# A one-core decoder step: cached pages compressed in the first front, and 24 expert rows summed on another engine

## The chip, the cores and the metric

The program runs on one core of a Trainium2 chip as one launch. Its time is device microseconds of that core. The core has TensorE (PE, matrix products; its weight loads are shown as PEld), VectorE (DVE), ScalarE (ACT), GpSimd (POOL, which here only issues gathers) and SyncE (SP, which issues most other transfers), and 16 DMA engines that all queues share.

## The reference

One layer of a hybrid decoder, with shared weights, for a prompt of 512 tokens and for 8 samples that each add one token to a past of 512. With D = 2048 and everything in float32:

```
h = rms_norm(x);  z = h @ w_in        # retention q/k/v/gate, sparse-attention q/k/v, memory q, merge gates
A = retention(z)                      # 4 heads, a state of 128 x 256 per head, chunks of 128 tokens
B = sparse_attention(z)               # compressed blocks, chosen blocks, a window; the samples read cached pages
C = cross_attention(z, memory)        # 256 memory tokens, 4 heads; the samples read a cached memory
x += (sum over c of gate_c * (branch_c @ w_branch[c])) @ w_out
h = rms_norm(x);  x += peer(h)        # 8 heads x 16 chosen experts per token
compress(rows): blocks of 32 rows + pos_emb, einsum('bnlgd,lde->bnge', blocks, w)
peer(h): the 128 best experts of a token by product keys; u = peer_u[eid];
         w = softmax(score) * gelu(h . u);  sum over the 128 of w * peer_v[eid]
```

`compress` turns every 32 rows of keys (and of values) into one row, by 32 products with matrices of 128x128. For the samples the rows come from a paged pool: each sample has 4 pages of 128 rows, each page with two heads of 128. In `peer`, 128 tokens at a time need 128 rows of 2048 from `peer_u` and as many from `peer_v`: one gather brings one chosen row for each of the 128 tokens, 1 MB. The prompt has four such tiles of tokens (0 to 3), the samples one small tile.

## The kernel before, in words

**Sections.** The program is a series of stages (`stage_*`), each with a program for every engine. TensorE, ScalarE, VectorE and SP meet at the end of each stage (`meet`, L156 to L158): each drains and waits until all four have arrived, so a stage lasts as long as its slowest engine, SP's waits among them. POOL does not meet; it runs through its list of gathers as fast as its semaphores let it.

**Two fronts.** `front` (L2436) runs attention, projections, residual and the routing queries for one group: first group A (tokens 0 to 255, tiles 0 and 1), then group B (tokens 256 to 511, tiles 2 and 3, and the 8 samples). Inside a front the order is: norm, projection, retention (`stage_retention`, L654; in the second front also `stage_retention_sample`, L1208, which loads the samples' states, updates and stores them), the swish gate (`stage_retention_gate`), a merge (`stage_merge`), the gates, the sparse attention's projection and rows, the compress stages, block choice (`stage_nsa_pick`), attention (`stage_nsa_attend`), the samples' attention over cached pages (`sample_nsa`: scores, softmax, values), a merge, memory attention (`sample_memory`, with `ms` for cached scores and `mv` for cached values), a merge, the output projection (`po`), residual (`stage_residual`, L1949), norm, and the projection to routing queries (`pq`). Weights of the projections and merges come through a ring of four slots of 1 MB (`WeightRing`) that SP fills ahead.

**Compress.** `stage_compress` (L842) loads pages (128 KB each, four in flight, one per page number of a sample), lets TensorE turn each (two transposes of 128x128), lets VectorE copy the turned page into `kc`, and then does 32 products over all columns collected, with weights that ScalarE's queue loads in eight chunks of 256 KB, two in flight. A column is one block of 32 rows. The first group's two stages (keys, values) have 16 columns of their own and one for the position bias. The second group's four stages have 4 samples each, 128 columns; two of them also have the group's own 16.

**The first group's experts run behind the second front.** After front A, `stage_first_scores` starts POOL's gathers for tiles 0 and 1: 128 rows of `peer_u` for each tile, then 128 of `peer_v` for each. VectorE consumes them during front B: `first_group_stream` (L2183) is a generator that yields after each row; a `dot_row` multiplies a gathered row with `hx` and sums it to one number per token, an `add_row` adds a gathered row times its weight to `hx`. How many rows VectorE does in which stage is written out by hand: `Group.bg` (L253 ff.) takes so many steps, and `trunk` gives the lists:

```
pace = dict(norm=4, first=[...], project=(2, 2, 1, 1), merge=(5, 2), small=1, retention=2, states=2, attend=2,
            compress=1, cached=(13, 10, 7, 5), memory=(18, 16))
```

`project` is used by all projections of front B, the output projection and `pq` too. What the stream has not done when front B ends is done at the start of the last experts (`left = 4 * PICKS - G.done`).

**Slots.** Gathers go into a ring of five slots of 1 MB (`RING`, `plan_picks`, L2028). Row number k uses slot k mod 5, and POOL waits for the row five before it to be used (`pick.free`) ahead of each gather, strictly in this order. The last experts have a ring of eleven: the same five slots and six more (`more`). Their first five gathers wait, by `before=`, until the first ring's last rows have been used.

**Last experts.** `stage_last_experts` (L2239) routes tile 2 in four pieces on VectorE with the leftover rows between them, then routes tile 3 and the samples while it takes the dot products of tiles 2 and 3 (the u phase), then sums `peer_v`: of every eight rows VectorE adds five and TensorE three (the v phase). TensorE sums a row by a product with a diagonal matrix: ScalarE writes the identity scaled by each token's weight (`wdiag`), TensorE multiplies it with the row, 4 x 512 columns, into PSUM. VectorE adds PSUM to the result at the end. The load of the residual rows (`x1`, 2 MB) is issued by SP at the start of the stage, and the store of tile 1's result by POOL between the first gathers.

**Waits of SP.** In the second front's `stage_retention` SP stores the retention state and waits for it (L677 ff.); in `stage_residual` SP stores the sum for each tile and waits for all. Both waits end before SP meets the others.

## Time and profile before

| | |
|---|---|
| median of 3 runs | 5473.07 us (5466.39 to 5487.82) |
| the profiled execution | 5492.68 us, of which the span is 5490.9 us |
| granted TensorE clock, mean of the span | 0.776 of full speed |
| instructions | 39210 |
| busy: TensorE (PE) | 3581.6 us (65%) |
| busy: VectorE | 2954.2 us (54%) |
| busy: POOL | 1899.5 us (35%) |
| busy: ScalarE | 370.4 us (7%) |
| read from HBM | 1502.70 MB, 278 GB/s over the span |
| gathers (queue q0) | 1094.78 MB |

No engine is busy throughout: the two fronts are TensorE's for the most part, the time after about 3909 us VectorE's and the DMA's. A stage's window in the table of windows starts and ends where the engines meet. In the timeline a row begins with the start in us and the length of a run of equal instructions, and ends with the idle time before it and what released it.

### The profile page before, as it was taken

What the parts mean: (1) busy time and instruction counts of PE and PEld (TensorE: products, weight loads), DVE (VectorE), ACT (ScalarE), POOL (GpSimd) and SP (SyncE); (2) the same over time, 40 slices, a digit from 0 to 9 for tenths busy, and PEclk for the clock granted to TensorE, in tenths of its full rate; (3) what the DMA queues carried; (4) which work ended last, traced back from release to release, by engine and by line L of the source; (5) the groups of instructions that cost most, each with busy time, mean ns of one, the idle gap of its engine ahead of it and who ended that gap; (6) DMA issues with size and microseconds to landing.
All of it is one profiled execution on the core that took longest, in us unless ns stands there. A gap on an engine that the chain in (4) does not pass through costs nothing. (4 is left out here: it accounts for less than half of the span.)

```text
span 5490.9 us, 39210 instructions
## 1 busy us (share of the span) xinstructions
PE 3581.6 (65%) x14876; PEld 2846.3 (52%) x14876; DVE 2954.2 (54%) x3778; ACT 370.4 (7%) x907; POOL 1899.5 (35%) x1048
## 2 busy tenths in 40 slices
PE   7889968989878698644558869974400000266666
PEld 6778867878766587533457759864300000122222
DVE  1120222110169655555844665555799999865554
ACT  1010102010010000000200010000000000000000
POOL 0000000000014443232433633533558677766654
PEclk9999969999988598755757975987755555577888
DMA  4434432434459798775667988996779998989998
GB/s 144 147 110 153 133 98 82 148 127 172 138 187 344 285 368 317 284 283 212 241 263 288 387 318 335 362 393 245 293 293 421 387 409 332 419 362 422 422 422 360
DMA packets 404413, 1524.36 MB, mean 278 GB/s; under 512 B 41394, under 2 KB 102162, under 8 KB 267546
## 3 DMA queue, kind: packets, MB, share of 16 engines
q0 software_dynamic: 150336, 1094.78, 49.3%
q1 hardware_dynamic: 215618, 410.26, 21.7%
q10 hardware_dynamic: 38272, 16.82, 1.1%
q8 instruction: 118, 1.93, 0.1%
q14 instruction: 69, 0.57, 0.0%
HBM read 1502.70 MB, written 23.23 MB: 278 GB/s over the span
## 5 line engine op out<-in xcount | busy, mean ns | idle before, releaser
L2042 POOL DMA_INDIRECT ring<-in_peer_u,eid x256 | 450.0, 1758 | 2456.8 <-DVE gate L2128 1610.4
L2042 POOL DMA_INDIRECT ring<-in_peer_v,eid x256 | 518.7, 2026 | 644.4 <-DVE hx L2052 569.9
L1899 PE MATMUL m_psg<-hT,W 128*128 128x256 f32 (+1 forms) x3072 | 687.6, 386 | 28.2 <-DVEq L158 18.0
L1899 PEld LDWEIGHTS m_psg<-hT,W 128*128 128x128 f32 x3072 | 589.4, 192 | 123.4 <-DVEq L158 20.0
L2052 DVE SCALAR_TENSOR_TENSOR hx<-ring,dots,hx 128x2048 f32<-128x2048 f32 x256 | 601.5, 2350 | 93.2 <-DMA ring<-in_peer_v,eid 77.2
L2047 DVE SCALAR_TENSOR_TENSOR ring<-ring,hx 128x2048 f32<-128x2048 f32 x256 | 577.0, 2285 | 54.6 <-DMA ring<-in_peer_u,eid 31.2
L470 PE MATMUL pr_ps<-hT,W 128*128 128x256 f32 (+1 forms) x1536 | 343.3, 386 | 3.7 <-DVEq L158 3.7
L2042 POOL DMA_INDIRECT ex_more<-in_peer_u,ex_eid x138 | 283.9, 2057 | 124.0 <-DVE ex_more L2047 83.8
L470 PEld LDWEIGHTS pr_ps<-hT,W 128*128 128x128 f32 x1536 | 295.2, 192 | 50.3 <-DVEq L158 4.1
L2047 DVE SCALAR_TENSOR_TENSOR ex_more<-ex_more,h 128x2048 f32<-128x2048 f32 x138 | 308.9, 2286 | 11.0 <-DMA ex_more<-in_peer_u,ex_eid 10.5
L2310 PE MATMUL ex_ps<-ex_more,ex_wdiag 128*128 128x512 f32 x408 | 221.2, 705 | 122.8 <-DMA ex_more<-in_peer_v,ex_eid 118.8
L470 PE MATMUL pn_ps<-hT,W 128*128 128x256 f32 (+1 forms) x1280 | 288.7, 387 | 3.9 <-SPq L158 3.5
L2294 PE MATMUL ex_ps<-base,ex_ef 8*128 8x8 f32 x1 | 0.3, 269 | 435.5 <-DVE ex_gate L2128 435.5
L2052 DVE SCALAR_TENSOR_TENSOR ex_x<-ex_more,ex_dots,ex_x 128x2048 f32<-128x2048 f32 x87 | 204.6, 2351 | 124.0 <-DMA ex_more<-in_peer_v,ex_eid 114.7
L470 PEld LDWEIGHTS pn_ps<-hT,W 128*128 128x128 f32 x1280 | 246.0, 192 | 42.7 <-SPq L158 3.6
L1937 DVE TENSOR_TENSOR m_sg<-m_sg,m_psu 128x256 f32<-128x256 f32 (+1 forms) x64 | 27.2, 425 | 446.2 <-PE m_psu L1899 442.3
L2047 DVE SCALAR_TENSOR_TENSOR ring<-ring,h 128x2048 f32<-128x2048 f32 x118 | 264.1, 2285 | 3.6 <-DMA ring<-in_peer_u,ex_eid 3.4
L2042 POOL DMA_INDIRECT ex_more<-in_peer_v,ex_eid x138 | 207.7, 1505 | 167.5 <-PE ex_ps L2310 98.5
L470 PE MATMUL po_ps<-mT,W 128*128 128x256 f32 (+1 forms) x1024 | 238.1, 397 | 32.1 <-DMA W<-in_w_out 17.8
L2310 PE MATMUL ex_ps<-ring,ex_wdiag 128*128 128x512 f32 x360 | 185.5, 675 | 106.0 <-DMA ring<-in_peer_v,ex_eid 106.0
L2042 POOL DMA_INDIRECT ring<-in_peer_u,ex_eid x118 | 227.0, 1924 | 51.5 <-issue 35.7
L2136 PE MATMUL ex_ps<-sk,qT 64*128 64x128 f32 (+1 forms) x96 | 9.2, 367 | 355.2 <-DVE ex_gate L2102 354.7
(499 smaller groups left out, 5130.4 us busy)
## 6 DMA issues: line engine op xcount, KB each, us to landing
W<-in_w_in SPq DMA_DIRECT2D x200, 1024.0 KB, 5.2
W<-in_w_branch SPq DMA_DIRECT2D x48, 1024.0 KB, 7.5
W<-in_w_out SPq DMA_DIRECT2D x32, 1024.0 KB, 5.1
W<-in_w_mem_kv SPq DMA_DIRECT2D x16, 1024.0 KB, 5.0
W<-in_peer_wq SPq DMA_DIRECT2D x16, 1024.0 KB, 5.1
ms_keys<-in_cache_mem_k SPq DMA_DIRECT2D x8, 1024.0 KB, 11.8
mv_vals<-in_cache_mem_v SPq DMA_DIRECT2D x8, 1024.0 KB, 15.6
na_x<-in_x_prompt SPq DMA_DIRECT2D x4, 1024.0 KB, 7.0
```

The source lines that it names most:

```text
L470: last = nc.tensor.matmul(ps[:, b, 0:C], n.W.slot(base + 4 * i + kq)[:, k, b * P:(b + 1) * P], src[:, 4 * kq + k, 0:C], start=(kq == 0 and ...
L1899: last = nc.tensor.matmul(out[:, b, 0:C], n.W.slot(unit)[:, k, b * P:(b + 1) * P], rows[:, k0 + k, 0:C], start=(first and k == 0), stop=(f ...
L1937: nc.vector.tensor_tensor(sg[:, b, :], sg[:, b, :], ps_u[:, b, 0:C], ALU.mult)
L2042: nc.gpsimd.indirect_dma_start(pick.row, None, table, bass.IndirectOffsetOnAxis(ids, 0)).then_inc(pick.landed[0], 16)
L2047: nc.vector.scalar_tensor_tensor(pick.row, pick.row, 1.0, h, ALU.mult, ALU.mult, accum_out=out).then_inc(pick.used[0], 1)
L2052: nc.vector.scalar_tensor_tensor(x, pick.row, weight, x, ALU.mult, ALU.add).then_inc(pick.used[0], 1)
L2136: last = nc.tensor.matmul(out[0:rows, a * PH + h, :], qT[64 * a:64 * a + 64, h, c0:c0 + rows], sk[64 * a:64 * a + 64, h, :], start=True, s ...
L2294: nc.tensor.transpose(ps_t[:, 0, :], router.ef[0:NS, :], n.ident[0:NS, 0:NS])
L2310: last = nc.tensor.matmul(ps[:, pick.tile % 2, c * 512:(c + 1) * 512], wdiag[:, i // ON_PE % 2, i % ON_PE, :], pick.row[:, c * 512:(c + 1) ...
```

## The change

First, the first front's two compress stages take the cached pages of all 8 samples as well (32 pages each, 273 columns: 16 own, 256 of the samples, one of the bias). `kc` then lies in the gather ring, which front A doesn't use. The second front has two compress stages in place of four, without pages and with 16 columns. The results `cks` and `cvt` are kept from one front to the other.

Second, the last 24 rows of the first group's `peer_v` sums (of tile 1) leave the stream. In the last experts ScalarE writes 24 scaled identities into `wleft`, which lies in the space of `x1`; TensorE waits for each row and sums it into PSUM, between the scores of tile 3 and those of the samples; VectorE adds the sum to `hx` after the first piece of tile 3's routing and its dot products. The load of `x1` waits until TensorE has summed, and the store of tile 1's result moves from POOL's queue to SP's.

Third, smaller parts: the wait for the retention state's store moves one stage on, that for the residual's store moves into the next norm, ahead of VectorE's first overwriting; the norm writes its squares into the tile that it keeps; the residual's tiles are freed before `pq`; the cached memory values are loaded two deep in place of four; `more` becomes separate tiles; and the paces change.

```
 def stage_norm(...):
+                squares = sq[0:rows, :] if keep is None else keep[0:rows, i, :]
+                if keep is not None and i == 0:
+                    dve.wait_ge(n.x1_stored, 16 * (2 if G.index == 0 else 5))
 def stage_retention(...):                                  # SP
-                sp.dma_start(p_ret..., n.state[:, :, :]).then_inc(stored, 16)
-                sp.wait_ge(stored, 16)
+                sp.dma_start(p_ret..., n.state[:, :, :]).then_inc(n.ret_stored, 16)
 def stage_retention_sample(...):                           # SP, at its end
+            sp.wait_ge(n.ret_stored, 16)
-def stage_compress(nc, tag, n, G, m, Z, pool, pos, w, dst, samples, first, pace=0):
+def stage_compress(nc, tag, n, G, m, Z, pool, pos, w, dst, samples, first, pace=0, room=None):
-        kc = sb("kc", [P, COLS * CMP])
+        kc = sb("kc", [P, COLS * CMP]) if room is None else room[:, 0:COLS * CMP]
-    SLOTS = 4                                              # stage_cached_values: now an argument, 2 for "mv"
 def stage_residual(...):                                   # SP
-                sp.dma_start(dram[...], x[0:rows, t, :]).then_inc(stored, 16)
-            sp.wait_ge(stored, 16 * len(tiles))
+                sp.dma_start(dram[...], x[0:rows, t, :]).then_inc(n.x1_stored, 16)
 def first_group_stream(nc, n):
         for pick in v_picks[0][t]:
-            add_row(nc, dve, pick, n.dots[:, t, pick.k:pick.k + 1], n.hx[:, t, :])
-            yield "row"
+            if t == 0 or pick.k < PICKS - LEFT:
+                add_row(nc, dve, pick, n.dots[:, t, pick.k:pick.k + 1], n.hx[:, t, :])
+                yield "row"
 def stage_last_experts(...):
+        left = n.first_picks[1][0][1][PICKS - LEFT:]
+        wleft = x1[:, :, :].rearrange("p a d -> p (a d)")[:, 0:LEFT * P].rearrange("p (i q) -> p i q", q=P)
-                    if t == 2 and pick.k == RING + MORE:   # POOL
-                        nc.gpsimd.dma_start(y_prompt[P:2 * P, :], n.hx[:, 1, :]).then_inc(n.stored, 16)
             for j in range(3):                             # TensorE
                 if j:
-                    pe.wait_ge(shifted, j)
+                    pe.wait_ge(taken, j)
                 key_scores(nc, ps_s, qT, j * P, P if j < 2 else NS, n.sk).then_inc(scored, 1)
+                if j == 1:
+                    pe.wait_ge(left_ready, 1)
+                    for i, pick in enumerate(left):
+                        pe.wait_ge(*pick.landed)
+                        for c in range(4):
+                            last = nc.tensor.matmul(ps[:, 1, c * 512:(c + 1) * 512], wleft[:, i, :], pick.row[:, c * 512:(c + 1) * 512],
+                                                    start=(i == 0), stop=(i == LEFT - 1))
+                        last.then_inc(pick.used[0], 1)
+                    pe.drain().then_inc(left_summed, 1)
+            for i, pick in enumerate(left):                # ScalarE, first thing
+                last = nc.scalar.activation(wleft[:, i, :], n.ident, ACT.Copy, scale=n.dots[:, 1, pick.k:pick.k + 1])
+            last.then_inc(left_ready, 1)
-            left = 4 * PICKS - G.done                      # VectorE
+            rest = 4 * PICKS - LEFT - G.done
             for piece in range(PIECES):
                 route(0, piece, P, eid[:, 0, :])
-                G.bg(left * (piece + 1) // PIECES - left * piece // PIECES)
+                G.bg(rest * (piece + 1) // PIECES - rest * piece // PIECES)
             for piece in range(PIECES):
+                if piece == 1:
+                    dve.wait_ge(left_summed, 1)
+                    nc.vector.tensor_tensor(n.hx[:, 1, :], n.hx[:, 1, :], ps[:, 1, :], ALU.add)
+                    dve.drain().then_inc(left_added, 1)
                 route(1, piece, P, eid[:, 1, :])
                 dots_of(2, piece)
             sp.dma_start(onehot[:, :], n.c["onehot"]).then_inc(onehot_loaded, 16)
+            sp.wait_ge(left_summed, 1)                     # SP; the loads of x1 follow
+            sp.wait_ge(left_added, 1)
+            sp.dma_start(y_prompt[P:2 * P, :], n.hx[:, 1, :]).then_inc(n.last_stored, 16)
 def front(...):
-                    if G.samples:
-                        stage_compress(nc, tag("c" + name), n, G, m, None, *args, range(4), False, pace=pace["compress"])
-                        stage_compress(nc, tag("d" + name), n, G, m, Zkv, *args, range(4, 8), False, pace=pace["compress"])
+                    if second:
+                        stage_compress(nc, tag("c" + name), n, G, m, Zkv, *args, [], False, pace=pace["compress"])
                     else:
-                        stage_compress(nc, tag("c" + name), n, G, m, Zkv, *args, [], True)
+                        stage_compress(nc, tag("c" + name), n, G, m, Zkv, *args, range(NS), True,
+                                       room=n.ring[:, :, :].rearrange("p r d -> p (r d)"))
 def trunk(...):
-        pace = dict(..., project=(2, 2, 1, 1), ..., small=1, retention=2, states=2, attend=2,
-                    compress=1, cached=(13, 10, 7, 5), memory=(18, 16))
+        pace = dict(..., project=(2, 2, 1, 1), ..., small=2, retention=2, states=3, attend=2,
+                    compress=4, cached=(14, 11, 7, 6), memory=(19, 17), plain=(2, 2, 2, 1))
```

`plain` is the pace of the output projection and `pq`; the other projections keep `project`.

## Rows read from the trace of the kernel before

**Rows 1.** The page's slices: what the DMA moved in 40 equal parts of the span.
```profile
GB/s 144 147 110 153 133 98 82 148 127 172 138 187 344 285 368 317 284 283 212 241 263 288 387 318 335 362 393 245 293 293 421 387 409 332 419 362 422 422 422 360
```

**Rows 2.** Windows: us, busy (xcount) of PE, PEld, DVE, ACT, POOL, PEclk, DMA share, GB/s.
```profile
751.60:797.50 45.90, 30.26 (x130) 28.72 (x130) 1.16 (x6) 1.23 (x2) 0.00 (x0) 0.51 0.32 93
1800.40:1874.10 73.70, 59.45 (x204) 48.70 (x204) 51.36 (x75) 2.67 (x10) 35.31 (x16) 0.52 0.86 310
1874.10:1902.50 28.40, 8.11 (x16) 4.87 (x16) 24.77 (x28) 7.58 (x13) 2.81 (x3) 0.50 0.53 194
2292.60:2552.20 259.60, 102.55 (x384) 79.19 (x384) 130.91 (x166) 1.24 (x2) 64.81 (x48) 0.55 0.73 273
2553.70:2583.00 29.30, 6.58 (x32) 6.47 (x32) 18.75 (x50) 1.70 (x2) 3.44 (x3) 0.51 0.29 101
2930.70:2937.30 6.60, 0.00 (x0) 0.00 (x0) 4.53 (x5) 1.70 (x2) 3.52 (x2) 0.50 0.12 17
3354.60:3415.10 60.50, 54.74 (x256) 54.69 (x256) 37.84 (x17) 0.00 (x0) 22.76 (x16) 0.50 1.00 403
3614.70:3760.50 145.80, 127.37 (x512) 104.69 (x512) 56.43 (x24) 6.07 (x16) 28.22 (x25) 0.91 0.83 322
3909.40:4081.60 172.20, 5.63 (x64) 5.25 (x64) 163.41 (x256) 1.59 (x2) 91.97 (x42) 0.53 0.66 263
4081.60:4796.00 714.40, 31.10 (x66) 12.72 (x67) 687.17 (x940) 1.90 (x3) 532.60 (x271) 0.50 0.95 393
```

**Rows 3.** Groups by line, VectorE's stream: a compress stage (2368.8:2429.4), then 3909.4:4081.6.
```profile
L2047 DVE SCALAR_TENSOR_TENSOR ring<-ring,hx 128x2048 f32<-128x2048 f32 x12 | 27.2, 2283 | 0.1
...
L2052 DVE SCALAR_TENSOR_TENSOR hx<-ring,dots,hx 128x2048 f32<-128x2048 f32 x46 | 108.1, 2351 | 4.5 <-issue 0.4
```

**Rows 4.** Timeline of VectorE: in the samples' retention, then in the last experts.
```profile
1852.13 1.41 DVE L1312 SCALAR_TENSOR_TENSOR rs_new<-rs_st,rs_psk 128x256 f32<-128x256 f32 x4 [10.46 <-DMA rs_st<-in_state_ret]
...
3924.03 26.79 DVE L2052 SCALAR_TENSOR_TENSOR hx<-ring,dots,hx 128x2048 f32<-128x2048 f32 x11
```

**Rows 5.** Timeline of compress stages: first front's products, second front's page issues and products.
```profile
759.92 3.68 PE L903 MATMUL ck_ps<-ck_kc,ck_w 128*128 128x17 f32 x16 [1.10 <-DMA ck_w<-in_cmp_w_k]
...
2370.22 18.61 SPq L874 DMA_DIRECT2D dk_page<-in_cache_cmp_k  x8
...
2419.42 4.29 PE L903 MATMUL dk_ps<-dk_kc,dk_w 128*128 128x144 f32 x16 [8.46 <-DMA dk_w<-in_cmp_w_k]
```

**Rows 6.** DMA issues in the second front's compress stages: KB each, median us to landing.
```profile
dk_page<-in_cache_cmp_k SPq DMA_DIRECT2D x2, 128.0 KB, 2.1
...
ck_w<-in_cmp_w_k ACTq DMA_DIRECT2D x2, 256.0 KB, 22.3
```

**Rows 7.** Waits of SP: first front's residual (1420:1449), second front's retention (1737:1875).
```profile
SPq L158 <- DMA x_after_attention<-x: 3.8, 1, 3.8
...
SPq L158 <- DMA out_p_ret<-state: 16.0, 1, 16.0
```

**Rows 8.** The page's DMA issues: loads of the cached memory, keys and values.
```profile
ms_keys<-in_cache_mem_k SPq DMA_DIRECT2D x8, 1024.0 KB, 11.8
mv_vals<-in_cache_mem_v SPq DMA_DIRECT2D x8, 1024.0 KB, 15.6
```

**Rows 9.** Timeline of TensorE in the memory scores: two samples in a row.
```profile
3275.40 3.65 PE L1366 MATMUL ms_pst<-base,ms_keys 128*128 128x128 f32 x16 [14.58 <-DMA ms_keys<-in_cache_mem_k]
...
3285.53 3.65 PE L1366 MATMUL ms_pst<-base,ms_keys 128*128 128x128 f32 x16
```

**Rows 10.** DMA issues of gathers in the window 3926:3937.
```profile
ring<-in_peer_v,eid POOLq DMA_INDIRECT x4, 6.9
```

**Rows 11.** Windows in the last experts where TensorE multiplies without a gap.
```profile
4782.90:4824.10 41.20, 41.20 (x48) 15.76 (x48) 13.78 (x12) 0.00 (x0) 6.57 (x7) 0.50 0.79 314
...
4870.30:4877.30 7.00, 7.00 (x17) 2.85 (x15) 4.70 (x2) 0.80 (x2) 5.78 (x5) 1.00 1.03 427
```

**Rows 12.** Timeline of POOL: the second group's first gather.
```profile
4079.85 2.48 POOL L2042 DMA_INDIRECT ring<-in_peer_u,ex_eid  x1 [7.64 <-DVE hx L2052]
```

More of the change, by code:

```diff
@@ L44 @@
 MORE = 6
+LEFT = 24
 SLOTS_W = 4
@@ L340, in stage_norm @@
         xt = sb("x", [P, 2, D]) if held is None else held
[L341 removed]
+        sq = sb("sq", [P, D]) if keep is None else None
+        st = sb("st", [P, len(tiles), 3])
         ps = es.enter_context(nc.psum_tensor(tag + "_ps", [P, 2, 4, 512], F32))
@@ L364, in _ @@
                     act.wait_ge(loaded[i % 2], 16 * (i // 2 + 1))
-                nc.scalar.activation(sq[0:rows, :], xt[0:rows, i % slots, :], ACT.Square, accum_out=st[0:rows, i, 0:1])
+                squares = sq[0:rows, :] if keep is None else keep[0:rows, i, :]
+                nc.scalar.activation(squares, xt[0:rows, i % slots, :], ACT.Square, accum_out=st[0:rows, i, 0:1])
                 act.drain()
@@ L1462, in _, with stage_cached_values @@
                 nc.vector.tensor_copy(new_weight, s_[:, keys:total])
-def stage_cached_values(nc, tag, n, G, pt, units, dblocks, npg, loads, load, acc, add, pace=0):
+def stage_cached_values(nc, tag, n, G, pt, units, dblocks, npg, loads, load, acc, add, SLOTS=4, pace=0):
     rows = pt.shape[2]
@@ L1712, in sample_memory @@
         stage_row_softmax(nc, "mf", n, rows, st, 2, pt)
-        stage_cached_values(nc, "mv", n, G, pt, MH, 2, 2, 1, cached(n.i["cache_mem_v"][0]), acc[:, :, :], False, pace=pace[1])
+        stage_cached_values(nc, "mv", n, G, pt, MH, 2, 2, 1, cached(n.i["cache_mem_v"][0]), acc[:, :, :], False, SLOTS=2, pace=pace[1])
         for d in range(2):
@@ L2254, in stage_last_experts @@
         s0 = sb("s0", [P, 2 * PH, PK])
-        more = sb("more", [P, MORE, D])
-        ring = Ring([n.ring[:, s, :] for s in range(RING)] + [more[:, s, :] for s in range(MORE)], n.last_landed, n.last_used,
+        more = [sb(f"more{s}", [P, D]) for s in range(MORE)]
+        ring = Ring([n.ring[:, s, :] for s in range(RING)] + [m[:, :] for m in more], n.last_landed, n.last_used,
                     before=[(n.used[s], -(-(4 * PICKS - s) // RING)) for s in range(RING)])
@@ L2499, in front @@
             if G.samples:
-                sample_nsa(nc, n, G, Zq, cks, cvs, svrows, grow, oT, pace["cached"])
+                sample_nsa(nc, n, G, Zq, n.cks, cvs, svrows, grow, oT, pace["cached"])
                 stage_first_gelu(nc, n, G)
@@ L2577, in trunk @@
         y_prompt, y_sample = o["y_prompt"][0], o["y_sample"].rearrange("b o d -> (b o) d")
-        pace = dict(norm=4, first=[(4, 0, 0, 0), (1, 1, 2, 1)] + 4 * [(2, 2, 1, 1)], project=(2, 2, 1, 1), merge=(5, 2), small=1, retention=2, states=2, attend=2,
-                    compress=1, cached=(13, 10, 7, 5), memory=(18, 16))
+        pace = dict(norm=4, first=[(4, 0, 0, 0), (1, 1, 2, 1)] + 4 * [(2, 2, 1, 1)], project=(2, 2, 1, 1), merge=(5, 2), small=2, retention=2, states=3, attend=2,
+                    compress=4, cached=(14, 11, 7, 6), memory=(19, 17), plain=(2, 2, 2, 1))
         with ExitStack() as attention:
```

35 lines of the change are left out of this document (19 added, 16 removed).

## Prediction, made before the changed kernel was run

> **What bounds the kernel now.** I read the slices of the page first, then the span cut at the points where the engines meet (a stage ends when SP, TensorE, ScalarE and VectorE have all arrived), then, stage by stage, who arrived last and what it had waited for. The slices show three regimes: a first front without gathers, where the DMA moves 80 to 170 GB/s; a second front in which the gathers of the first group's experts run beside it; and from about 3900 us the last experts, at some 420 GB/s, the most that any slice shows [rows 1]. In the stage windows the reader is to see that the second front pays for cached pages four times in 259.6 us, though TensorE is busy for 102.55 of them, while the first front's two compress stages take 45.9 us [rows 2]. In the last experts the first 172.2 us are VectorE (163.41 busy): 46 leftover sums and four routing pieces. The next 714.4 us are VectorE too (687.17).
>
> A row of the stream is one gather of 1.05 MB (128 tokens' rows of 8 KB) and one VectorE instruction: 2.28 us in the first table, 2.35 in the second [rows 3], 2.44 there with the pause behind it (11 in 26.79 [rows 4]). The DMA alone needs 1.05 MB / 422 GB/s = 2.49. The last experts still sum 46 rows [rows 3], so the stream has done 466 of 512 before them. Counting the changed pace lists by hand, it will have done 474 of its 488: 14 remain there, and 24 go to TensorE.
>
> **The parts, in microseconds.**
>
> **First front's compress.** Each of its two stages gets 32 pages and 273 columns instead of 17. Four pages are in flight; SP issued its eight pages, four rounds, in 18.61, so 4.65 a round, with stream rows between the evictions [rows 5]. The first group has no stream: a round is then a landing of 2.1 [rows 6], two transposes, the wake-up and the issue, which I put at 3.5. First page after 5, eight rounds 28 (37 at 4.65). Then 32 products: eight of 144 columns took 4.29 at the half clock [rows 5], so 273 columns cost up to 32 x 0.536 x 273/144 = 33, about half of it at the full clock, and weight loads leave a gap of 1.1 per two chunks [rows 5]. I take 24, partly half and partly full. Each stage is 5 + 28 + 24 = 57, both 114, against 45.9: **+68** (+56 to +100).
>
> **Second front's compress.** Four stages become two without pages, each with 16 rows in one go. VectorE needs 16 x 2.4 = 39 per stage. The weights are late: the first chunks landed after 22.3, behind the copies of the cached window [rows 6], and a chunk fetched beside gathers kept TensorE waiting 8.46 [rows 5]. I put the first stage at 58 and the second at 44: 102 against 259.6, **-158** (-180 if VectorE's 39 sets both, -135 if every chunk pair meets the gathers). The 16 rows that these stages no longer hide go elsewhere, below.
>
> **Stores that SP no longer waits out.** SP waited 3.8 for the residual's store in the first group [rows 7]; the later wait on VectorE comes after ScalarE's square, which covers it: **-4**. If that cover were gone it would cost the same 3.8 back. In the second retention SP waited 16.0 for the state [rows 7], of which the last two rows cover some 4.5: -11.6. But the state is now in flight in the next stage, whose loads queue behind it, and that stage gets 24 rows instead of 16. It already stopped VectorE 10.46 for a load [rows 4]; 24 rows of 1.05 MB and 9 MB of states are 34 MB, 80 at 420 GB/s, after a start that is late by 5. I take 87 against 73.7: the pair is **+2** (-8 to +12).
>
> **Rows moved.** VectorE is the last to arrive in the second group's swish gate (28.4) and block choice (29.3) [rows 2]; four rows more each cost 4 x 2.28: **+18**. The gelu stage loses two rows: **-3.5** of 6.6 [rows 2]. One row more in each of three cached stages and in the memory scores starts before TensorE's long chain and stays under it: nothing; were TensorE no longer last there, 2.4 each.
>
> **Memory values with two buffers.** The stage is TensorE's now: 54.74 busy of 60.5, the DMA share 1.00 [rows 2]. Four loads in flight land after 15.6 each; with two buffers, as in the memory scores, after 11.8 [rows 8]. A product takes 54.74/8 = 6.8. With two buffers a load starts when the sample before last is done, so two samples take 11.8 + 6.8 = 18.6 instead of 13.7. Three such pairs add 15; the gathers finish sooner, which the merge behind gets back, some 3: **+12** (0 if the loads keep up, +30 at 15.6 and more).
> The rows speak for the longer wait: in the memory scores, loads two deep came every 10.1, just as fast as TensorE's 10.1 of work asked for them [rows 9], with nothing to spare, and here TensorE asks every 6.8. So I stay with +12.
> The Trainium skill, DMA: Bandwidth & Descriptors, section "Queues, rings and completion order", says that each DMA engine takes its queues in turn, a packet from each that has work. By that a single load would keep its queue's share, this term would be nothing, and the sum 5409.
>
> **Projections at the end.** The output projection gets four rows more, pq two, since the last pace is 2, 2, 2, 1. TensorE is stalled there by weights (127.37 busy of 145.8 [rows 2]): 18.4 for 24 rows, 0.8 a row, somewhat more at the margin: **+5** and **+3** (0 to +12).
>
> **Last experts.** ScalarE's 24 scaled identities run while VectorE routes and cost nothing. VectorE's opening is 172.2 - 46 x 2.44 = 60 of routing; with 14 rows it is 60 + 34 = 94. But a row can only be fetched when a slot of the five-slot ring is free, in order: four of VectorE's 14 rows come after the last routing piece, so all but one of the 24 rows are fetched only from about 86 on, landing 6.9 later [rows 10]. On TensorE a row of four 512-column products takes 3.5 at the full clock (two in 7.00, clock 1.00) and 6.9 at half (six in 41.20, clock 0.50) [rows 11]. So the first is slow and 22 follow at 3.5: 93 + 7 + 77 = 177. The second group's first gathers wait for those very slots, as they wait for VectorE's rows now, at 170.5 into the stage [rows 12]: they start 3.5 later. VectorE does the next routing's first piece meanwhile, but what follows is fed by the DMA: the loads of the residual rows, 2.1 MB, now start here (+5), the store of 1 MB leaves this stretch (-2.5), and the sum is added from PSUM (+2.4). Together **+6** (-5 to +15). The next 528 rows go as before.
>
> **Sum.** 68 - 158 - 4 + 2 + 18 - 3.5 + 12 + 8 + 6 = -51.5. The profiled execution took 5492.7, 0.36% above the median of the three runs, 5473.1; the profile gives 5441, and at the median's level 5421. A difference of 0.5%, 27 us, is about what a measurement of this kernel can tell from none.
>
> **The rivals.** *The sums run at the half clock.* Place: the 23 rows that follow each other. If TensorE stays at 1.2 GHz they take 23 x 6.9 = 159 instead of 84: +75, 5496, slower than before. It decides if rows arrive further apart than TensorE needs. For: TensorE was idle before, and it stayed at 0.50 through 41.2 us of products with eight partitions [rows 11]. Against: these products have 128 partitions, as those that reached 1.00, and gathers come every 2.5. Chance 0.06.
> *The DMA stretches every stage that takes rows*: the values at their upper end (+18), both second compress stages at -135 (+23), the first front at the round of 4.65 (+9 each of two): 5421 + 59 = 5480. For: a share of 1.00 there. Against: the ring holds only five rows. Chance 0.14.
> *Loads keep their share* in the memory values, and the second compress stages are set by VectorE's 39: -12 - 22, 5387. For: the gathers' five slots are often all waiting for VectorE, and then the loads have the DMA to themselves. Against: the share of 1.00. Chance 0.15. The queue-turn rule of the Trainium skill, named above, would bring about the first half of it.
> *The sums do lie under the routing*, as the change says, so that the second group's gathers start at 94: -77, 5344. It would need slots that are free earlier; the ring is strictly in order. Chance 0.03.
> My forecast has 0.62, its own range 5395 to 5450.
>
> **How the numbers follow.** The range takes my forecast's range, the rival of the kept shares and part of the stretched stages: 5375 to 5465. Faster by over 0.5% means below 5446: nearly all of the forecast, the kept shares and the hidden sums, 0.76. Within 0.5%, 5446 to 5500: most of the stretched stages, the half clock and the forecast's edge, 0.2. Slower takes the worst of both together, 0.04.
>
> **What would show it.** The first front's compress stages last 50 to 65 us each, the second's 40 to 60; the state's store is waited for by nobody; the stage behind it lasts 80 to 90; memory values show TensorE waiting for loads; in the last experts VectorE sits idle for some 70 us from about 108 us in, waiting for gathers, while TensorE sums at a clock near 1.00. I am wrong if that idle time is absent, if TensorE's rows take 7 us, or if the first front's pages come at more than 5 us a round.

## The result, and the profile after

The changed kernel took 5495.07 us (5491.6 to 5500.27, five runs) against 5473.07: a ratio of 1.0032 [1.0018, 1.0047]. In a later comparison, with 12 and 22 runs on one chip, it was 1.0024 [1.0011, 1.0036]. So it is a quarter to a third of a per cent slower, inside the 0.5% that the prediction counted as no difference, where a gain of 52 was forecast. Stage by stage, one profile against the other, the changes cancel to +2.5 us: the spans are 5490.9 and 5493.3. Both profiles of the kernel before lie in the upper part of that kernel's own runs, so its median is further from the changed kernel's than its profiles are.

The slices of the changed kernel answer to [rows 1]: the ten slices from the 31st on, which are the last experts', hardly differ.

```profile
GB/s 145 148 111 151 131 116 44 138 123 153 176 115 286 348 315 405 304 283 259 265 233 313 372 340 297 361 405 263 221 294 422 388 409 332 420 362 422 422 422 358
```

The windows of the same stages as in [rows 2], in the same columns: the first front's two compress stages, the samples' retention, the swish gate, the second front's two compress stages, block choice, memory values, the output projection, the last experts up to their first dot product, and the u phase.

```profile
750.90:881.60 130.70, 97.11 (x258) 48.65 (x258) 28.82 (x72) 1.24 (x2) 0.00 (x0) 0.71 0.32 97
1870.00:1963.40 93.40, 60.78 (x204) 49.28 (x204) 69.44 (x91) 2.67 (x10) 53.09 (x24) 0.50 0.95 350
1963.40:2001.10 37.70, 7.67 (x16) 4.53 (x16) 33.63 (x36) 7.57 (x13) 15.65 (x10) 0.55 0.77 291
2389.50:2516.90 127.40, 29.74 (x128) 28.34 (x128) 73.28 (x66) 1.24 (x2) 55.37 (x32) 0.50 0.82 325
2518.80:2557.70 38.90, 7.01 (x32) 6.90 (x32) 27.60 (x57) 1.70 (x2) 15.25 (x7) 0.50 0.42 153
3331.20:3407.70 76.50, 55.54 (x256) 55.06 (x256) 40.17 (x18) 0.00 (x0) 30.01 (x17) 0.50 0.85 343
3603.50:3752.70 149.20, 123.67 (x512) 102.03 (x512) 65.84 (x28) 6.05 (x16) 30.35 (x29) 0.95 0.88 344
3905.40:4085.00 179.60, 92.82 (x288) 43.07 (x288) 101.17 (x290) 8.71 (x26) 53.30 (x37) 0.77 0.56 203
4085.00:4794.00 709.00, 23.62 (x29) 9.25 (x30) 677.12 (x875) 1.90 (x3) 530.39 (x266) 0.50 0.96 394
```

The reader is to see the two large terms: the first front's compress went from 45.9 to 130.7, +84.8, and the second's from 259.6 to 127.4, -132.2. In the second, neither TensorE (29.74) nor VectorE (73.28) fills the 127.4: something else is waited for.

The DMA view of that stretch in the changed kernel, from 2420 to 2452 us, names it. The columns of the first two rows are packets, MB and share of the 16 engines; q0 carries the gathers, q10 the compress weights. The issues give KB each and median us to landing.

```profile
q0 software_dynamic: 1617, 11.74, 88.2%
q10 hardware_dynamic: 1654, 0.82, 8.9%
issues: line engine op xcount, KB each, median us to landing
ck_w<-in_cmp_w_k ACTq DMA_DIRECT2D x4, 256.0 KB, 15.1
ring<-in_peer_u,eid POOLq DMA_INDIRECT x9, 10.8
```

Both queues got as many packets, 1617 and 1654, but a gather's packet is some 7.3 KB and a weight's 0.5 KB: the weights move 0.82 MB in 32 us. That they hold TensorE is seen in its waits in the first of the two stages (us in total, times, longest). The longest of them, 35.7, has a second reason: from 2397 to 2413 the copies of the cached window, which SP issues right ahead of the stage, ran on queue q1.

```profile
PE ck_ps L907 <- DMA ck_w<-in_cmp_w_k: 63.4, 6, 35.7
...
q0 software_dynamic: 444, 3.24, 50.5%
q1 hardware_dynamic: 54, 2.48, 37.4%
q10 hardware_dynamic: 93, 0.05, 1.0%
```

A packet of the copies is some 46 KB on average. Beside them the weights got 93 packets in 16 us, and the first chunk landed 29.9 after its issue.

In the last experts the timeline shows the forecast's order of things. TensorE, VectorE and POOL, in this order:

```profile
3981.41 5.06 PE L2303 MATMUL ex_ps<-ring,ex_x 128*128 128x512 f32 x8 [69.35 <-DMA ring<-in_peer_v,eid]
3999.66 81.72 PE L2303 MATMUL ex_ps<-ring,ex_x 128*128 128x512 f32 x184 [13.18 <-DMA ring<-in_peer_v,eid]
...
4084.03 2.29 DVE L2050 SCALAR_TENSOR_TENSOR ring<-ring,h 128x2048 f32<-128x2048 f32 x1 [72.21 <-DMA ring<-in_peer_u,ex_eid]
...
4078.72 0.93 POOL L2045 DMA_INDIRECT ring<-in_peer_u,ex_eid  x1 [13.30 <-PE ex_ps L2303]
```

One row is summed at 3981, as soon as its gather has landed; the other 23 follow only from 3999.66 on, 94 us into the stage, when VectorE's routing and its 14 rows are over. The second group's first gather starts 173.3 into the stage, where it was 170.5 [rows 12], and VectorE stands idle for 72.21 us.

### The profile page after: what moved, and what is told of

Read it like the earlier page. It is cut to its first block and busy times, and to the rows that moved or that the text cites. A ratio compares the mean times of both kernels' runs of the same rounds, so it can differ in the third digit from the quotient of the medians.

```text
span 5493.3 us, 39253 instructions
## 1 busy us (share of the span) xinstructions
PE 3651.5 (66%) x14940; PEld 2851.0 (52%) x14940; DVE 2907.6 (53%) x3753; ACT 377.1 (7%) x931; POOL 1885.9 (34%) x1047
## 5 line engine op out<-in xcount | busy, mean ns | idle before, releaser
L2045 POOL DMA_INDIRECT ring<-in_peer_u,eid x256 | 474.2, 1852 | 2390.6 <-DVE gate L2131 1692.0
L2045 POOL DMA_INDIRECT ring<-in_peer_v,eid x256 | 475.9, 1859 | 722.5 <-DVE hx L2055 610.7
L2055 DVE SCALAR_TENSOR_TENSOR hx<-ring,dots,hx 128x2048 f32<-128x2048 f32 x232 | 545.2, 2350 | 96.1 <-DMA ring<-in_peer_v,eid 83.9
L2045 POOL DMA_INDIRECT ring<-in_peer_u,ex_eid x118 | 226.4, 1918 | 59.7 <-issue 35.7
```

Source lines behind the costliest of these rows:

```text
L2045: nc.gpsimd.indirect_dma_start(pick.row, None, table, bass.IndirectOffsetOnAxis(ids, 0)).then_inc(pick.landed[0], 16)
L2055: nc.vector.scalar_tensor_tensor(x, pick.row, weight, x, ALU.mult, ALU.add).then_inc(pick.used[0], 1)
```

## The experiments

Each ratio is to the kernel before, run beside it on the same chip; four chips took part, on which the median of before was 5482 to 5486. "Against the changed kernel" is the difference to the changed kernel's own ratio of 1.0024, which was taken on one of them; by the two intervals such a difference is good to some 10 us either way. The stages of two profiles stand beside it.

**The kernel before once more** (no edit).

> The kernel before, unchanged, profiled a second time. The change's stages, one profile against the other, add up to only 2.5 us, while the medians differ by 22. Theory A: the profiled execution of before was itself some 20 us above that kernel's usual time; then a second profile has a span near 5470, and the stages that are shorter than in the first are those where loads meet gathers. Theory B: a profiled execution of this kernel is always longer than its others; then the span is again within 8 of 5491, and the 20 us are in no stage that the change touches.

5485.94 median of eight runs, ratio 0.9995 [0.9984, 1.0005]; span of the profile 5488.1; the 25 runs beside it had a median of 5484.48 and lay between 5476 and 5498. Theory A failed: the second profile is only 2.8 below the first, and its stages agree with the first's within 5.1 each. The span is what theory B gave, and both profiled executions lie in the upper part of the runs; that this is always so, two executions can't show. The five runs of the first comparison, 5473, lay 11 lower. The prediction took 20 us off its sum for the level of those runs; here 8 would have been right.

**VectorE's rows first.**

```
-            for piece in range(PIECES):
-                route(0, piece, P, eid[:, 0, :])
-                G.bg(rest * (piece + 1) // PIECES - rest * piece // PIECES)
+            G.bg(rest)
+            for piece in range(PIECES):
+                route(0, piece, P, eid[:, 0, :])
```

> The changed kernel, with VectorE's 14 leftover rows ahead of the four routing pieces instead of between them; nothing else moves. Theory: the 24 sums lay behind the routing because the five slots are used strictly in order and four of VectorE's rows came after the last piece. With the rows first, VectorE is through them after 14 x 2.44 = 34, TensorE's sums run from about 36 to 36 + 84 = 120 beside the routing (34 to 94) and the next routing's first piece (to 108); the second group's first gather starts near 117 into the last experts instead of 173, the first dot product near 124 instead of 179, and the time falls by 50 to 58, to some 5440. Rival: sums and routing slow each other down, or TensorE stays at the half clock while VectorE routes, 6.9 a row; then the sums end at 36 + 165 = 200 and the time rises by some 25.

5443.18 us, ratio 0.9926 [0.9910, 0.9943]: 0.98% or 54 us against the changed kernel; the last experts last 1534.9 instead of 1587.4, and no other stage moves by more than 2.5. TensorE's and VectorE's timeline in this kernel, whose last experts start at 3905.6:

```profile
3945.98 83.83 PE L2303 MATMUL ex_ps<-ring,ex_x 128*128 128x512 f32 x192
...
4032.46 2.29 DVE L2050 SCALAR_TENSOR_TENSOR ring<-ring,h 128x2048 f32<-128x2048 f32 x1 [22.70 <-DMA ring<-in_peer_u,ex_eid]
```

All 24 sums now follow each other from 40 us on, 3.5 each, beside the routing, and the first dot product comes at 126.9 instead of 178.6. The granted clock is 0.96 over these 83 us, so the half clock did not come.

**The sums back on VectorE.** All edits of the 24 sums undone (`LEFT` = 0, no `wleft`, the loads and the store as before).

> The changed kernel without the sums on TensorE: all 512 rows are VectorE's again, 38 of them in the last experts, between the routing pieces as before; scores, loads and the store are as in the kernel before. Theory: as the change stands, the sums cost more than they bring, since they follow the routing: VectorE's opening is 60 + 38 x 2.44 = 153, the second group's first dot product comes near 153 + 14 = 167 instead of 178.6, and the feed from there is VectorE's as before; the last experts last 1561 to 1575 instead of 1587.4 and the time falls by 12 to 26. Rival: the sums on TensorE do bring something, 24 rows off VectorE; then the time rises by 10 or more.

5471.87, ratio 0.9982 [0.9969, 0.9995]: 0.42% or 23 us faster than the changed kernel; the last experts last 1560.6. VectorE's opening, and the first dot product 165.6 into the stage:

```profile
3919.70:4074.50 154.80, 4.11 (x64) 3.73 (x64) 146.24 (x249) 1.59 (x2) 76.16 (x35) 0.53 0.59 238
```

As the change stands, its sums on TensorE cost 23 to 27 us, because they follow the routing; with VectorE's rows ahead of it (the run before) the last experts are 1560.6 - 1534.9 = 26 shorter than without the sums. These two kernels differ in the order of the rows too; the sums back together with the rows first were not run.

**The pages back in the second front.** Four stages of pages there, none in the first front, `compress=1`.

> The changed kernel with the cached pages back in the second front, four compress stages of 12 rows (pace 1), everything else changed. Theory: the move is worth 132 - 85 = 47 in the compress stages, but those stages hid 48 rows and now hide 32. Undone, the stream is through before the last experts, no row of VectorE's lies between the routing pieces, and the 24 sums run beside the routing: the first dot product comes near 100 into the last experts instead of 179. So +47 and -75 to -80: the time falls by 20 to 40. Rival: the move brings its 47 and the rows are not its price; then the time rises by 30 to 50.

5511.53, ratio 1.0048 [1.0030, 1.0067]: slower by 13 to 16. Both sides of the expectation failed. The compress stages give +45, near the 47 expected (257.3 + 45.5 against 258.1), but the last experts last 1588.1, unchanged. The windows of three cached stages show why, first in this kernel, then in the changed one:

```profile
2835.20:2884.90 49.70, 27.77 (x128) 27.53 (x128) 15.89 (x15) 0.00 (x0) 14.00 (x7) 0.50 0.64 233
2884.90:2912.00 27.10, 22.73 (x96) 19.47 (x96) 0.29 (x1) 5.95 (x16) 0.00 (x0) 0.50 0.25 78
2916.00:2933.40 17.40, 13.79 (x64) 13.73 (x64) 0.22 (x1) 0.00 (x0) 0.00 (x0) 0.50 0.39 121
```

```profile
2788.70:2847.00 58.30, 27.93 (x128) 27.61 (x128) 25.09 (x23) 0.00 (x0) 17.33 (x11) 0.50 0.72 270
2847.00:2879.90 32.90, 23.21 (x96) 19.68 (x97) 15.96 (x15) 5.95 (x16) 14.28 (x7) 0.50 0.75 288
2883.80:2909.40 25.60, 14.43 (x64) 14.02 (x64) 11.37 (x11) 0.01 (x1) 9.40 (x5) 0.50 0.77 287
```

The 16 extra rows don't run through to the last experts: the stream can't pass the gelu, so it was through its 256 rows of the first table early and the cached stages went without (VectorE 0.29 and 0.22 busy). Those stages are 22.6 shorter for it. This prices the move: 45 in the compress stages, less 23 for the 16 rows that the cached stages hold instead, less some 7 in the sum of the other stages, leave 15.

**Weights ahead.** Eight chunk slots in place of two, in the second front's compress stages.

```
-        wt = sb("w", [P, 2, LC, P])
+        wt = sb("w", [P, WS, LC, P])          # WS = 8 in the second front; all eight issued at the stage's start
```

> The changed kernel, where the second front's two compress stages have all eight weight chunks in flight from their start instead of two. Theory: those stages (72.9 and 54.5) are set by the weights: a chunk landed 17.7 after its issue while gathers ran, two in flight, so 9.8 a chunk, and the first chunk 29.9 after its issue. With all eight queued at the start they overlap; the stages fall to what VectorE's 16 rows need, 39 to 50 each, and the time by 25 to 45. Rival: the gathers hold the DMA whatever is queued (2 MB of weights and 17 MB of rows a stage, 19 MB at 420 GB/s is 45); then the chunks only queue up elsewhere, VectorE's rows wait instead, and the time falls by less than 12.

5487.02, ratio 1.0005 [0.9994, 1.0015], 10 us under the changed kernel, which the two intervals don't clear: the second stage fell from 54.5 to 40.5, the first took 76.0 instead of 72.9. ScalarE's and TensorE's timeline in the first stage, which starts at 2397.5:

```profile
2397.47 61.12 ACTq L916 DMA_DIRECT2D ck_w<-in_cmp_w_k  x8
2458.63 0.62 ACT L922 COPY ck_kc<-Zkv 128x512 f32<-128x512 f32 x1 [74.12 <-issue]
2459.35 13.80 PE L907 MATMUL ck_ps<-ck_kc,ck_w 128*128 128x16 f32 x64 [67.94 <-ACTq L159]
```

Of the loads the rival was right in the first stage, the theory in the second. In the first, the first chunk landed 30.1 after its issue and the next three some 9.8 apart, no faster than two deep. But the eight were never all under way: the eight issues took ScalarE 61.12, the fourth alone 25.15. Its copy into `kc`, which the first product needs, stood behind them, so the length of 76.0 is in part the edit's own doing. The last chunk landed 66.5 into the stage. In the second stage no gather was in flight at the start, and the chunks landed 2.7 to 11.7 after issue.

**The window's copies early as well.**

```
-            if G.samples:                      # stage_rows, right ahead of the compress stage
-                for name in names[4:]:
-                    sp.dma_start(n.o["s_" + name]..., n.i["cache_" + name]...)
+            def copy_window(sp): ...           # the same two copies, ahead of the first front's second merge
```

> The changed kernel with all eight weight chunks in flight (as in the run of that name) and the two copies of the cached window issued in the first front's second merge instead of right ahead of the second front's first compress stage. With the chunks alone that first stage stayed at 76.0 (the second fell to 40.5): its first chunk landed 30.1 after its issue and the next ones 9.8 apart. Theory: the copies ahead of it hold the DMA for some 20 us, so that the gathers are queued by the time the weights come to move, and then a chunk of 262144 bytes in 512-byte packets gets one packet for each 8 KB packet of a gather; without the copies the chunks land before the gathers, as in the second stage, and the first stage falls to 39 to 46. The time falls by 40 to 55 against the changed kernel. Rival: the gathers alone hold the weights back, since they start 2.7 after them; then the stage stays above 58 and the time falls by less than 30.

5468.2, ratio 0.9967 [0.9954, 0.9979]: 31 against the changed kernel, less than the 40 to 55 of the theory. The windows of the two stages and the DMA view of each:

```profile
2392.20:2432.30 40.10, 13.80 (x64) 13.73 (x64) 36.59 (x33) 0.62 (x1) 31.43 (x15) 0.50 0.99 381
2432.30:2495.90 63.60, 13.80 (x64) 13.73 (x64) 37.02 (x33) 0.62 (x1) 39.51 (x18) 0.50 0.88 354
```

```profile
ck_w<-in_cmp_w_k ACTq DMA_DIRECT2D x8, 256.0 KB, 4.3
...
cv_w<-in_cmp_w_v ACTq DMA_DIRECT2D x8, 256.0 KB, 29.4
```

The first stage is VectorE's now; its first chunk landed 2.8 after issue, where it took 30.1 behind the copies. The second lost what it had won: three gathers, not five, were in flight when it began, and its first chunk landed 14.0 after issue and the next four 9.8 apart. Here too the issues took ScalarE 48.74, and TensorE began only at 2481.80, behind the copy into `kc`. The last chunk landed 56.3 into the stage; with its products of 1.9 the weights account for some 58 of the 63.6, an estimate. So which of the two comes first, requests or gathers, makes a stage of 40 or of some 58. The copies early with two chunks in flight were not run.

**Both stages' weights ahead.** A tile of 13 chunk slots: eight chunks of the first stage and five of the second are requested at the first stage's start, the last three at the second's; the copies early too.

> The changed kernel with the window's copies in the first front, and with the second front's weights requested at the start of its first compress stage: all eight chunks of the first stage and five of the second; the last three of the second follow at its start. In the run with early window copies the first stage fell to 40.1, and the second rose to 63.6, its chunks 9.4 apart: at its start five gathers were in flight. Theory: whichever requests are there first move first, and a chunk beside gathers takes 9.4; with three chunks left the second stage needs 14 + 2 x 9.4 = 33 for them, less than VectorE's 37, and both stages last 40 to 44: the time falls by 40 to 50 against the changed kernel. Rival: the second stage's five chunks in the first stage only push back its gathers, and the stage's end stays at 54 or more: the time falls by less than 32.

5459.54, ratio 0.9952 [0.9937, 0.9967]: 39 against the changed kernel, just under the 40 to 50 expected.

```profile
2388.20:2435.20 47.00, 13.81 (x64) 13.73 (x64) 36.68 (x33) 0.62 (x1) 19.71 (x16) 0.50 0.99 384
2435.20:2476.40 41.20, 13.80 (x64) 13.72 (x64) 36.59 (x34) 0.62 (x1) 31.77 (x15) 0.50 1.01 395
```

88.2 for both instead of 127.4: the 39 us were the wait for weights, and without it the forecast's 102 would have been beaten. The first stage is 47.0 and not 40.1, since ScalarE needed up to 9.6 us to issue one of the later requests, and its copy into `kc` stands behind them.

**Columns side by side.** `kc` with the position in the block outside and the column inside.

```
-            kv = kc[:, :].rearrange("p (c l) -> p c l", l=CMP);  ... kv[:, :, l]
+            kv = kc[:, :].rearrange("p (l c) -> p l c", l=CMP);  ... kv[:, l, :]
```

> The changed kernel with kc laid out so that the columns of one product lie side by side (l outside, column inside) instead of 32 elements apart; the copies into kc scatter instead. The first front's 32 products of 273 columns took 29.9 a stage, 0.47 a record in the first 4 us at a granted clock of 0.50 and 0.45 at 1.00, so the clock did nothing for them, while the merges' products of 256 columns that lie together take 687.6/1536 = 0.45 for both records. Theory: reading the columns 128 bytes apart sets the pace; side by side a product takes 0.48 at the full clock, 32 of them 16 to 22, and each of the two first-front stages falls from 65 to 52 to 57; the time by 14 to 28, less what VectorE's scattered copies add. Rival: the products are held by something else (weight loads, the length of the chain in PSUM); then 29 to 30 stay and the time moves by less than 4, or rises with the scattered copies.

5475.42, ratio 0.9982 [0.9967, 0.9997]: 23 against the changed kernel; the two stages fell by 9.4 and 7.9, to 55.8 and 57.6. The groups by line of the first stage, in the changed kernel and in this one (instructions, then busy us, mean ns, and idle time before):

```profile
L907 PE MATMUL ck_ps<-ring,ck_w 128*128 128x273 f32 x64 | 29.9, 642 | 0.6 <-DVEq L940 0.6
```

```profile
L908 PE MATMUL ck_ps<-ring,ck_w 128*128 128x273 f32 x64 | 19.0, 450 | 3.3 <-DMA ck_w<-in_cmp_w_k 2.5 <-DVEq L947 0.8
```

29.9 became 19.0 with the same products and the same weights, at a mean clock of 0.91 to 0.94 in both. Record by record, two stretches of the changed kernel and one of this one:

```profile
784.90:789.00 4.10, 3.77 (x8) 2.67 (x9) 0.24 (x2) 0.00 (x0) 0.00 (x0) 0.50 0.00 0
800.00:815.00 15.00, 15.00 (x33) 6.42 (x31) 0.00 (x0) 0.00 (x0) 0.00 (x0) 1.00 0.18 52
...
797.00:801.20 4.20, 4.10 (x16) 2.87 (x16) 0.00 (x0) 0.00 (x0) 0.00 (x0) 1.00 0.39 110
```

With the columns apart a record took 0.47 at a granted clock of 0.50 and 0.45 at 1.00; side by side it took 0.26 at 1.00. VectorE's scattered copies took 16.8 instead of 13.5, mostly beside the pages.

**Values four deep again.** `SLOTS` back to four; the space comes from freeing the gates' weights after their use.

> The changed kernel, with the memory values loaded four deep again as before (the space comes from freeing the merge gates' weights after their use). Theory: the +15.9 of that stage (76.5 against 60.6) is the second buffer pair that is missing; it returns to 60 to 62 and the time falls by 12 to 16, a little given back by the merge behind. Rival: the stage is longer because it takes one row more and meets more gathers; then it stays above 72 and the time within 5.

5478.52, ratio 0.9982 [0.9972, 0.9992]; the stage fell by 15.7, with the same 17 rows:

```profile
3329.30:3390.10 60.80, 54.74 (x256) 54.69 (x256) 40.19 (x18) 0.00 (x0) 23.62 (x17) 0.50 0.99 404
```

Of the 23 us by the ratios some 15 are in the profile's stages; the rest is within the two intervals. The packets of gathers (q0) and of the loads (q1) show why two deep is slower. First the changed kernel from 3349 to 3361, with loads under way, then from 3339 to 3346, then this kernel from 3341 to 3373:

```profile
q0 software_dynamic: 453, 3.32, 65.8%
q1 hardware_dynamic: 439, 1.73, 35.5%
...
q0 software_dynamic: 366, 2.72, 99.8%
q1 hardware_dynamic: 1, 0.00, 0.0%
...
q0 software_dynamic: 1203, 8.68, 65.3%
q1 hardware_dynamic: 1201, 4.64, 36.2%
```

Where loads are under way the two queues get packet for packet. Two deep, the first two loads had landed by 3339.6 and the third was issued only at 3344.2, when TensorE was done with the first: in between the loads had nothing queued, and their turns went to the gathers.

**Two rows per sample in the retention.** `states=2`.

> The changed kernel with two stream rows per sample in the samples' retention instead of three, as before: 16 rows there instead of 24. The eight rows come back before the gelu: one in the last cached stage, seven in the gelu stage itself. Theory: the +20 of the samples' retention (93.4 against 73.6) is VectorE's eight rows at 2.4 each, not the state's store, which is in flight now while the stage starts (its first loads landed 11.4 and 12.4 after their issue, 4.1 and 5.1 before); it returns to 73 to 78, the gelu stage rises from 0.5 to 16 to 19, and the time stays within 8. Rival: the store and the loads behind it set the stage; then it stays above 84 and the time rises by 8 to 18.

5499.9, ratio 1.0018 [1.0008, 1.0029]: no different from the changed kernel's. The samples' retention and the gelu stage:

```profile
1871.30:1948.50 77.20, 60.33 (x204) 49.27 (x204) 51.36 (x75) 2.67 (x9) 36.32 (x18) 0.50 0.91 338
2899.10:2916.80 17.70, 0.00 (x0) 0.00 (x0) 15.64 (x14) 1.70 (x2) 13.12 (x7) 0.50 0.66 238
```

The state's store is still in flight at the start (the first loads landed 13.3 and 14.3 after issue), and the stage is 77.2: the store costs 3.6 of the 19.8 at most, the rows the rest. Seven rows in the gelu stage cost 17.2.

**The changed kernel once more** (no edit).

> The changed kernel, unchanged, on the chip of these runs, where the kernel before has a median of 5482 to 5484 over 25 runs instead of the 5473 over the first five. Theory A: the stages of two profiles of before and of seven kernels that share the changed kernel's untouched stages differ by +2 to +4 in the sum, and the first five runs of before were low; then the changed kernel is 0.05 to 0.25% slower than before here. Theory B: the 22 us between the first medians are the change's; then the ratio is 1.003 to 1.005 again.

5496.5, ratio 1.0024 [1.0011, 1.0036]. Theory A, at the upper end of its range; the interval reaches 1.0036, so the lower end of theory B isn't excluded. Its profiled execution here, 5489.9, is the second lowest of its twelve, while the two of before lie above or at the top of their runs. What sets one execution of a kernel 10 to 20 us apart from another is open.

**Five edits together**: rows first, values four deep, the copies early with the weights ahead, and the columns side by side.

> The changed kernel with five edits at once: VectorE's 14 rows ahead of the routing pieces (-52), the memory values four deep again (-15), the window's copies early and the compress weights ahead of the gathers (-40 to -50), and the columns of kc side by side (-17). Theory: they lie in different stages and add up: 120 to 135 less than the changed kernel, about 5360 to 5375, 2.0 to 2.3% under the kernel before. Rival: what one stage gains another gives back, since the gathers are the same; then less than 90 is left.

5369.21 (5365.24 to 5375.73), ratio 0.9795 [0.9778, 0.9812], 126 to 127 us under the changed kernel and 117 under the kernel before. The stages that were edited, in the order of the table of after:

```profile
748.90:862.80 113.90, 74.15 (x258) 46.52 (x258) 34.66 (x136) 2.12 (x4) 0.00 (x0) 0.67 0.38 111
2370.60:2456.30 85.70, 27.61 (x128) 27.46 (x128) 73.29 (x66) 2.16 (x4) 51.94 (x31) 0.50 1.01 400
3271.00:3331.90 60.90, 54.75 (x256) 54.69 (x256) 40.20 (x18) 0.00 (x0) 23.69 (x17) 0.50 0.99 401
3831.50:3958.00 126.50, 90.91 (x288) 43.59 (x288) 100.50 (x290) 8.72 (x26) 54.24 (x37) 0.87 0.76 286
```

They add up: -16.8, -41.7, -15.6 and, to the end of the last experts, -51.9.

## Why the prediction was wrong

It forecast -51.5 from the profile; the profiles give +2.5. The sum is off by 54, of which 43 lie in two terms, both of the compress stages.

- **First front's compress, +68, measured +84.8.** The pages came as forecast: the first product starts 34.3 into the stage, against 5 + 28. The step that failed is "I take 24, partly half and partly full": the products took 29.9 a stage. Their first records took 0.47 at a granted clock of 0.50, later ones 0.45 at 1.00, so a clock that doubled gave nothing, where the 24 had counted part of the products at its gain. Side by side the columns take 19.0: the operand that lies 128 bytes apart was the limit. The Trainium skill, SBUF — State Buffer, section "Specifications (TRN2)", says that SBUF is read in lines of 16 bytes, with a penalty for each access that crosses to a new line; columns 128 bytes apart are a new line each, and the run with columns side by side agrees.
- **Second front's compress, -158, measured -132.2.** The step that failed is "I put the first stage at 58 and the second at 44": they took 72.9 and 54.5. The prediction saw late weights, but took the first wait too short and gave few of the later ones a price. The first chunk of the first stage landed after 29.9 and not 22.3, behind the copies; that first wait went with the copies (the run with the copies early). And a chunk beside gathers takes some 9.8, since each queue gets packet for packet: eight chunks are 4224 packets, so one is 528, and beside the gathers' 1617 in 32 us that makes 10.4, an estimate. The end given for "every chunk pair meets the gathers", -135, was the right one. The Trainium skill, DMA: Bandwidth & Descriptors, section "Queues, rings and completion order", says that an engine takes a packet from each queue in turn; 1617 packets against 1654 agree, and the bytes follow the packets' sizes. The prediction weighed this rule for the memory values and not here, where it set the rate of the chunks.
- **Rows moved.** Gate and block choice +18.8 (forecast +18), the gelu stage -6.0 (-3.5). In the samples' retention the pair gave +8.0 instead of +2: 24 rows were priced by the DMA's 80 us, while VectorE's eight rows simply came on top (the run with two rows per sample). The row "under TensorE's long chain" was not quite free: with one row more, the cached scores rose by 1.7 and the values by 1.3 from the two profiles of before to the median of nine later ones. Only these two of the cached stages got one; the window stages kept 7 and 5 rows.
- **Memory values +15.9** (forecast +12, [rows 8]). Right, and for the reason given, that a load starts only when a buffer is free; shown by the four-deep run. What the prediction drew from the Trainium skill's rule of queues in turn, named there with its section, that a single load keeps its queue's share and the term is nothing, did not come true. The rule itself agrees with the trace (453 packets against 439), but it gives turns to a queue that has work, and from 3339 to 3346 the loads' queue had none (366 against 1).
- **Stores.** The first residual -3.7 (forecast -4). Projections +7.5 (+8).
- **Last experts +6.7** (forecast +6). Right step by step: the opening without the sums 93.6, gathers from 173.3 (174), a clock of 1.00 after the first rows, 72 us of idle VectorE. The rival with the sums under the routing named the condition, slots that are free earlier; the run with the rows first gave them, and the sums ran under the routing.
- **Level.** Profile and median of before were taken to be 20 apart; over the later runs they are 4 to 8.

By the number the rival of the half clock (5496) was nearest to 5495, and that is chance: from 4012 on, for all but the first rows, the sums ran at a granted clock of 1.00. *The DMA stretches every stage that takes rows* (5480) was nearest in what happened: its -135 for the second compress stages came true. Its +9 for each of the first front's stages came out near the +8.3 measured, but mostly from the products (5.9) and not from its round of 4.65, and the values stayed well under its upper end (+15.9 against +30).

## What to carry to other kernels

A row of background work costs its full time where the engine that does it is the last to arrive in the stage (+18.8 for eight rows), and in two cached stages where TensorE arrives last still 1.3 and 1.7 for one row; a move that shortens a stage also removes its cover. Work that waits for slots in a strict order starts behind the last thing ahead of it in that order, whatever engine it is on: put what frees the slots first. Small-packet loads belong ahead of a stream of large packets, not beside it; and what an engine has to compute belongs ahead of requests that may hold it.

## What the runs showed of the hardware

- Products with the moving operand 128 bytes apart took the same time at a granted clock of 0.50 and 1.00 (0.47 and 0.45 a record of 273 columns). Side by side a record took 0.26 at 1.00, and 32 products 19.0 instead of 29.9.
- Two queues with work got equal packets: 1617 and 1654 in 32 us for gathers and weights, hence 11.74 and 0.82 MB; 1203 and 1201 for gathers and the memory values four deep. A chunk of weights beside gathers came every 9.8 us, whether two were requested or as many as the queue took.
- Requests beside gathers held the engine that issued them: with the copies early, eight took ScalarE 4.78 us where no gather was in flight at the start, and 48.74 where three were.
- Three gathers that were in flight first put off the first chunk of weights from 2.8 to 14.0 us after its issue.
